# Output products of the hybrid layers by half of the columns, and the first half of the merged rows turned by a transposing transfer

**Trace summary.** The page is one execution under the profiler, slowest core; times in us unless marked ns, Lnnn a source line. Parts: engine busy times, 40 slices in busy tenths (PEclk is TensorE's granted clock), DMA queues, the critical chain, the costliest instruction groups (busy, mean ns, idle before and its releaser), DMA issues.

```text
span 1279.4 us, 17875 instructions
## 1 busy us (share of the span) xinstructions
PE 1273.8 (100%) x7124; PEld 1080.9 (84%) x7124; DVE 903.1 (71%) x1032; ACT 764.8 (60%) x1008; POOL 87.1 (7%) x77
## 2 busy tenths in 40 slices
PE   9999999999999999999999999999999999999999
PEld 7888888987778888888888999888888889998887
DVE  6577556687978755557668578966876767688575
ACT  6676545568746566645766765654467667556441
POOL 0000000000001000000343000000012620000000
PEclk9999999999999999999999999999999999999999
DMA  9676637542476876654565666576657565558562
GB/s 343 236 286 230 216 109 250 166 126 78 142 246 206 272 224 208 205 186 147 179 201 164 198 183 196 173 224 180 199 181 230 153 217 190 158 157 231 181 197 82
DMA packets 119298, 248.03 MB, mean 194 GB/s; under 512 B 62000, under 2 KB 62128, under 8 KB 119088
## 3 DMA queue, kind: packets, MB, share of 16 engines
q1 hardware_dynamic: 116400, 238.06, 58.1%
q10 hardware_dynamic: 2816, 8.84, 2.0%
HBM read 232.19 MB, written 1.05 MB: 182 GB/s over the span
## 4 chain that ended last, share of the span: by engine, by line
PE 92%; DVE 4%; ACT 2%; DMA 1%; issue 1%; POOL 0%; SPq 0%; ACTq 0%; another core or an unknown queue 0%; POOLq 0%; DVEq 0%
PE psum L2064 23%; PE psum L2085 23%; PE psum L2065 23%; PE psum L2070 5%; PE psum L2117 5%; PE psum L2071 5%; PE psum L2132 3%; PE psum L2263 2%; DMA raw<-weights 1%; PE psum L2517 1%; DVE w_lo L1295 1%; PE psum L2363 1%; PE psum L2503 0%; ACT w_hi L678 0%; DVE y_lo L1295 0%
## 5 line engine op out<-in xcount | busy, mean ns | idle before, releaser
L1295 DVE TENSOR_TENSOR w_lo<-raw,w_hi 128x1024 fp32r<-128x1024 f32 x219 | 265.3, 1221 | 136.0 <-ACT w_hi L678 134.5
L678 ACT ACTIVATE w_hi<-raw 128x1024 fp32r<-128x1024 f32 x219 | 229.4, 1055 | 137.7 <-PE psum L2085 90.6
L2064 PE MATMUL psum<-w_hi,x_hi 128*128 128x512 f32 x552 | 217.6, 394 | 0.3 <-ACT w_hi L678 0.3
L2065 PE MATMUL psum<-w_hi,x_lo 128*128 128x512 f32 x552 | 214.7, 389 | 0.0
L1295 DVE TENSOR_TENSOR y_lo<-raw,y_hi 128x1024 fp32r<-128x1024 f32 x139 | 168.8, 1221 | 59.0 <-ACT y_hi L678 58.1
L678 ACT ACTIVATE y_hi<-raw 128x1024 fp32r<-128x1024 f32 x139 | 146.2, 1055 | 71.8 <-PE psum L2085 37.6
L2085 PE MATMUL psum<-w_lo,x_hi 128*128 128x512 f32 x552 | 170.0, 389 | 0.0
L2064 PE MATMUL psum<-y_hi,x_hi 128*128 128x512 f32 (+1 forms) x376 | 148.0, 394 | 0.0
L2065 PE MATMUL psum<-y_hi,x_lo 128*128 128x512 f32 (+1 forms) x376 | 146.3, 389 | 0.0
L2064 PEld LDWEIGHTS psum<-w_hi,x_hi 128*128 128x128 f32 x552 | 103.8, 188 | 23.6 <-issue 2.6
L2085 PEld LDWEIGHTS psum<-w_lo,x_hi 128*128 128x128 f32 x552 | 103.7, 188 | 21.7 <-DVE w_lo L1295 0.4
(11 more groups left out here) (225 smaller groups left out, 2306.4 us busy)
## 6 DMA issues: line engine op xcount, KB each, us to landing
raw<-weights SPq DMA_DIRECT2D x406, 512.0 KB, 4.3
probs<-weights SPq DMA_DIRECT2D x8, 512.0 KB, 5.3
probs_t<-weights SPq DMA_DIRECT2D x8, 512.0 KB, 5.5
arena<-gains ACTq DMA_DIRECT2D x7, 512.0 KB, 4.5
arena<-gate_bias ACTq DMA_DIRECT2D x2, 1536.0 KB, 7.7
norm<-x_feat SPq DMA_DIRECT2D x4, 256.0 KB, 5.5
res<-x SPq DMA_DIRECT2D x2, 512.0 KB, 8.3
arena<-lru_w ACTq DMA_DIRECT2D x1, 1024.0 KB, 5.2
```

The source lines that it names most:

```text
L678: act.activation(slot(t)[0], raw_place(t), ACT.Copy).then_inc(hi_ready, 1)
L1295: dve.tensor_tensor(lo, raw_place(t), hi.bitcast(F32), ALU.subtract).then_inc(lo_ready, 1)
L2064: pe.matmul(out_, l_hi, r_hi, start=start, stop=False, skip_group_check=skip)
L2065: pe.matmul(out_, l_lo, r_hi, start=False, stop=False, skip_group_check=skip)
```

**Starting point.**

- median of 3 runs: 1280.6 us
- profiled execution: 1281.22 us
- its span in the trace: 1279.4 us
- TensorE matmul busy (PE): 1273.8 us (100%)
- VectorE busy (DVE): 903.1 us (71%)
- ScalarE busy (ACT): 764.8 us (60%)
- mean DMA rate: 194 GB/s
- chain that ended last: PE 92%, DVE 4%, ACT 2%, DMA 1%

**Task.**

```python
    g_a, g_b, g_c = jnp.split(jax.nn.sigmoid(gate_pre + b_gate), N_BRANCH, axis=-1)
    merged = g_a * (y_a @ w_out_a) + g_b * (y_b @ w_out_b) + g_c * (y_c @ w_out_c)
    return x + merged @ w_o
```

**Change tried.** The twelve tiles of the output products are now ordered by half of the columns first and by product second, on the host, on TensorE and on VectorE, so the first half of `merged2` is complete after six of the twelve tiles. This half is packed by ScalarE (`merged_pack`), turned by a transposing transfer that SyncE issues ahead of the load of tile 107 of the layer, and joined by VectorE (`merged_join`) into `probs_t`, from where the high and low parts are made. TensorE turns the second half only, as before. Two of the four-block spaces of `y1` that later weight tiles borrow come free two and four tiles later.

```diff
--- before.py
+++ after.py
@@ -98,7 +98,7 @@
     for layer in range(LAYERS):
         at, after = layer_at(layer), layer_at(layer + 1)
         wins += [(4, at + 19, after + 8, at + 15), (5, at + 107, after + 88, at + 103),
-                 (6, at + 103, after + 51, at + 99), (7, at + 103, after + 56, at + 95)]
+                 (6, at + 103, after + 51, at + 101), (7, at + 103, after + 56, at + 99)]
     return wins
 
 
@@ -392,10 +392,16 @@
 
         def unit_count(u, l):
 
-            return At(u + 1, l, UNITS_LAYER)
-
+            return At(u + 1, l, UNITS_LAYER + 1)
+
+        def merged_job(l):
+
+            return unit_count(UNITS_LAYER, l)
+
+        MERGED_SWAP_AT = 107
         UNIT_SWAPS = {At(LAYER_AT, l, LAYER_TILES) + 52 + 15 * u // 4: unit_count(u, l)
                       for l in range(LAYERS) for u in range(UNITS_LAYER)}
+        UNIT_SWAPS.update({At(LAYER_AT, l, LAYER_TILES) + MERGED_SWAP_AT: merged_job(l) for l in range(LAYERS)})
 
         def by_word(v):
 
@@ -1104,6 +1110,16 @@
                         act.wait_ge(lora_turned, At(1, l, 1))
                     act.activation(z, pair(fill_of(1 + j)), ACT.Copy).then_inc(act_freed, 1)
 
+                def merged_pack():
+
+                    act.wait_ge(merged_ready, At(4, l, 4))
+                    act.wait_ge(probs_joined, merged_job(l) - 1)
+                    words = merged2.bitcast(U16).rearrange("p t (h f s w) -> p h w t f s", h=2, s=P, w=2)
+                    dst = planes.rearrange("p (w f t s) -> p w t f s", w=2, f=4, t=TOK)
+                    for w in range(2):
+                        ins = act.activation(dst[:, w], words[:, 0, w], ACT.Copy)
+                    ins.then_inc(probs_packed, 1)
+
                 def dil_square(j):
 
                     z = norm[:, (j + 1) % 2, :].rearrange("p (t n) -> p t n", t=TOK)
@@ -1223,6 +1239,8 @@
                     refill(t + 3)
                     if 0 <= u < UNITS_LAYER:
                         probs_pack(u)
+                    if c == LAYER_CHUNKS + 1:
+                        merged_pack()
                     if c == 21:
                         act.wait_ge(values_read, At(4, l, 4))
                         bank_copies(y2_hi, 0, y_feat.rearrange("p f s -> p (f s)"), 0.5, heads_hi)
@@ -1261,11 +1279,11 @@
                 refill(t)
                 refill(t + 1)
                 refill(t + 2)
-                act.wait_ge(merged_turned, At(3, l, 2))
-                bank_copies(x_hi, 0, wide(4, 1024), 0.5, merged_hi)
+                act.wait_ge(probs_joined, merged_job(l))
+                bank_copies(x_hi, 0, probs_t, 0.5, merged_hi)
                 refill(t + 3)
                 refill(t + 4)
-                act.wait_ge(merged_turned, At(4, l, 2))
+                act.wait_ge(merged_turned, At(3, l, 1))
                 bank_copies(x_hi, 4, second_half(fill_of(LAYER_CHUNKS) + 4), 0.5, merged_hi)
                 refill(t + 5)
                 if l + 1 < LAYERS:
@@ -1842,15 +1860,16 @@
                     dve.tensor_tensor(v, v, sum_recip[:, lo:lo + n].unsqueeze(2).broadcast_to([P, n, 1024 // n]),
                                       ALU.mult).then_inc(probs_normed, 1)
 
-                def add_product(m, h):
+                def add_product(k):
+
+                    h, m = divmod(k, 3)
+                    fill = fill_of(LAYER_CHUNKS) + k
+                    dve.wait_ge(gate_squashed, At(2 * m + h + 1, l, GATE_CHUNKS))
 
                     part = slice(h * 512, (h + 1) * 512)
-                    dve.wait_ge(gate_squashed, At(2 * m + h + 1, l, GATE_CHUNKS))
-                    fill = fill_of(LAYER_CHUNKS) + 2 * m + h
+                    gated(merged2[:, :, part] if m == 0 else merge_tmp2, ga_t[:, m, :, part], fill).then_inc(dve_freed, 1)
                     if m == 0:
-                        gated(merged2[:, :, part], ga_t[:, 0, :, part], fill).then_inc(dve_freed, 1)
                         return
-                    gated(merge_tmp2, ga_t[:, m, :, part], fill).then_inc(dve_freed, 1)
                     dve.wait_ge(*freed(fill, l))
                     if m == 1:
                         step.link(dve.tensor_tensor(merged2[:, :, part], merged2[:, :, part], merge_tmp2, ALU.add))
@@ -1858,6 +1877,11 @@
                     for n in range(0, 512, 256):
                         half = merged2[:, :, h * 512 + n:h * 512 + n + 256]
                         dve.tensor_tensor(half, half, merge_tmp2[:, :, n:n + 256], ALU.add).then_inc(merged_ready, 1)
+
+                def merged_join():
+
+                    dve.wait_ge(probs_swapped, 16 * merged_job(l))
+                    dve.tensor_copy(by_word(probs_t.bitcast(U16)), by_plane(swapped)).then_inc(probs_joined, 1)
 
                 UB = len(UNITS1)
 
@@ -1909,7 +1933,7 @@
                         dve.sem_inc(dve_freed, 1)
                     if c == 23:
                         dve.wait_ge(weights_used, t)
-                        add_product(0, 1)
+                        add_product(1)
                     if 4 <= c <= 7:
                         dil_sum(c - 2)
                     if 0 <= u < UNITS_LAYER:
@@ -1970,7 +1994,7 @@
                     if c in (22, 23):
 
                         dve.wait_ge(weights_used, (t + 2))
-                        add_product(c - 22, 0)
+                        add_product(2 * (c - 22))
                     refill(t + 3)
                     if c == 21:
                         bank_rests(y2_lo, y2_hi, 0, y_feat.rearrange("p f s -> p (f s)"), 0.5, heads_hi, At(6, l, 4),
@@ -2019,16 +2043,17 @@
 
                 t = chunk_at(base, LAYER_CHUNKS + 2)
                 dve.wait_ge(weights_used, t)
-                add_product(1, 1)
+                add_product(3)
                 refill(t, 1)
+                merged_join()
                 dve.wait_ge(weights_used, t + 2)
-                add_product(2, 0)
+                add_product(4)
                 refill(t + 1)
-                bank_rests(x_lo, x_hi, 0, wide(4, 1024), 0.5, merged_hi, At(4, l, 4), merged_lo)
+                bank_rests(x_lo, x_hi, 0, probs_t, 0.5, merged_hi, At(4, l, 4), merged_lo)
                 refill(t + 2)
                 refill(t + 3)
                 dve.wait_ge(weights_used, t + 4)
-                add_product(2, 1)
+                add_product(5)
                 refill(t + 4)
                 bank_rests(x_lo, x_hi, 4, second_half(fill_of(LAYER_CHUNKS) + 4), 0.5, merged_hi, At(6, l, 4),
                            merged_lo)
@@ -2607,36 +2632,33 @@
                         dense(t + 6, (y2_hi[:, 6:, :], y2_lo[:, 6:, :]), (0,), 1024,
                               lambda tok, n0, n1: wide(4 + 2 * tok, 1024)[:, n0:n1], True, True)
 
-                def turn_merged(half):
-
-                    out_ = second_half(fill_of(LAYER_CHUNKS) + 4) if half else wide(4, 1024)
+                def turn_merged():
+
+                    out_ = second_half(fill_of(LAYER_CHUNKS) + 4)
                     for f in range(4):
                         if f % 2 == 0:
-                            pe.wait_ge(merged_ready, At(3 + 2 * half + f // 2, l, 4))
+                            pe.wait_ge(merged_ready, At(5 + f // 2, l, 4))
                         for tok in range(TOK):
-                            ins = turn(out_[:, f * SEQ + tok * P:f * SEQ + (tok + 1) * P],
-                                       merged2[:, tok, (4 * half + f) * P:(4 * half + f + 1) * P])
+                            ins = turn(out_[:, f * SEQ + tok * P:f * SEQ + (tok + 1) * P], merged2[:, tok, (4 + f) * P:(5 + f) * P])
                     ins.then_inc(merged_turned, 1)
 
 
-                for m in range(3):
-                    t = chunk_at(base, LAYER_CHUNKS + m)
-                    xs = ((y1_hi, y1_lo), (y1_hi[:, 4:, :], y1_lo[:, 4:, :]), (y2_hi, y2_lo))[m]
-                    if m == 0:
-                        pe.wait_ge(ya_lo, At(1, l, 1))
-                    if m == 1:
-                        pe.wait_ge(heads_lo, At(6, l, 4))
-                    for h in range(2):
-                        fill = fill_of(LAYER_CHUNKS) + 2 * m + h
+                for h in range(2):
+                    for m in range(3):
+                        t = chunk_at(base, LAYER_CHUNKS) + 6 * h + 2 * m
+                        xs = ((y1_hi, y1_lo), (y1_hi[:, 4:, :], y1_lo[:, 4:, :]), (y2_hi, y2_lo))[m]
+                        if h == 0 and m == 0:
+                            pe.wait_ge(ya_lo, At(1, l, 1))
+                        if h == 0 and m == 1:
+                            pe.wait_ge(heads_lo, At(6, l, 4))
+                        fill = fill_of(LAYER_CHUNKS) + 3 * h + m
                         fill_ready(fill, l)
                         for q in range(2):
-                            if m == 2 and h == 0:
+                            if h == 0 and m == 2:
                                 pe.wait_ge(heads_lo, At(7 + q, l, 4))
-                            dense(t + (2 * h + q), xs, (2 * q, 2 * q + 1), 512,
```

(11 more changed lines are left out.)

**Effect.** Slower: a run takes 0.58% more time than it did.

The changed kernel takes 1288.09 us (median of 4 runs, 1287.92 to 1288.59) beside 1280.77 us for the kernel before (4 runs, 1280.23 to 1281.06). The ratio is 1.0058 with a 95% interval of 1.0041 to 1.0076: slower by 7.3 us, and above the range of the prediction.

The account below looks back on a forecast made before the run. TensorE, busy for the whole span, was taken to bound the kernel, VectorE close behind. The terms, 1280.6 - 1.7 + 2 x 1.35, gave 1281.6 us; the forecast was 1281.4 us, between 1278.6 and 1284.4 us.

Parts of the forecast that it names:

- 1.7 us of turns saved on TensorE: Turns of the first half of the merged rows leave TensorE in both layers: 1.7 us saved, at most 0.2 us more.
- about 1.35 us lost in each layer: Join on VectorE in each layer's tail: adds 1.35 us, so each layer gives back its gain and perhaps 0.5 us more.
- the merged half would be complete at 1241.0 us and packed at 1243: First half in the second layer: merged at about 1241.0 us, packed at 1243, landed at 1246.7, joined at 1248.1.
- the wait for the transfer: VectorE, standing in order ahead of the join, waits some 1.5 us for a landing 3.7 us after its issue.
- The rests of the first half: VectorE's rests of x behind the join: about 1 us later than before, whose end lay near 1253.1 us.
- the reorder: Output products: only reordered, their number stays; the first half's last product done after six tiles, not ten.
- an addition of 1.2 us: VectorE in the tail: one addition of 1.2 us moves ahead into idle time, against the join and its wait.
- the second half: Second half of the merged rows, behind the first: also late by about 1 us.

**Why the prediction was wrong.**

The prediction was that the time stays within 0.2%, at 1281.4 us: 1.7 us of turns saved on TensorE, and about 1.35 us lost in each layer because the rests (the low parts of the turned merged rows, which VectorE makes) come late behind the join, which adds up to 1281.6 us. Measured were 1288.09 us, outside its range of 1278.6 to 1284.4 us.

**The main cause.** At the end of a layer VectorE, not TensorE, sets the time, and the change burdens VectorE there in two ways. The new order of the output products alone, with both halves turned by TensorE at the old places, took 1283.75 us against 1280.78: 3.0 us. The transfer and its join in the place of those turns cost the other 4.3 us (1288.09 against 1283.75). VectorE takes its work in program order, and the changed kernel makes it stand idle for the landing of the transposing transfer, 2.7 us in the first layer and 3.0 us in the second, with two weight tiles behind whose low parts it could have made. With nothing moved but these two low parts, to a place ahead of that wait, the kernel took 1283.62 us and not 1288.09: 4.4 of the 7.3 us come back.

The idle time is not all the transfer's own. With the new order and no transfer VectorE was idle for 2.69 us at the same place, for tiles on TensorE, and the landing in the second layer came 1.15 us after the time at which TensorE would have let it go on. With the join of 1.22 us the fifth of the six gated products, which stands next, is 2.37 us late. This lateness was still 2.30 us when the two low parts stood ahead of the wait; what they gave back is work that no longer stood behind it. The Trainium skill, "Trainium Architecture — The Big Picture", section "Inside one NeuronCore", says that each engine runs an instruction stream of its own and meets the others only through semaphores. The trace agrees: nothing behind the join started until the landing at 1251.7 us.

**Right: which engine, and which path.** The prediction named VectorE as close to full in the tail and the join in its order as the thing that makes the rests late. It said that the merged half would be complete at 1241.0 us and packed at 1243; the end of the second layer is entered 3.45 us later than before, and with this taken off, 1241.0 and 1243.1 were measured. The turns of the first half are gone from TensorE: it has 16 matmuls fewer, 7108 against 7124.

**Wrong in size: the wait for the transfer.** It was put at some 1.5 us, from the median landing of 3.7 us. The new transfers took 4.88 us in the first layer and 5.15 us in the second, each with an issue of over 2.8 us on SyncE where the others have a median of 1.6. The wait was 3.0 us in the second layer. The rests of the first half came 2.4 us late (1257.72 - 3.45 = 1254.27 against 1251.86) and not 1 us. Why these two transfers took longer than the median was not tested.

**Wrong: what the new order does to the weight tiles.** The prediction put the reorder at nothing, and even counted an addition of 1.2 us as moved into idle time. The addition did move, from behind the fourth gated product, but VectorE is idle there anyway. And by halves of the columns `y_a` is read until the eighth tile and not the fourth, so its space, which is lent to later weight tiles, comes free four tiles later and the weight tile that went there is split later. VectorE, allowed one low part at that place, spends it on this tile and has five of them behind the fifth gated product where it had four. Of the 3.0 us that the new order costs by itself, 1.6 us are this low part: with one low part let ahead besides, the kernel took 1282.13 us. The remaining 1.4 us go with the order that is left, in which the sixth gated product of the second layer is 0.63 us late, 0.49 us of it a gap ahead of the rests.

**Wrong: the second half.** Of the second half of the merged rows, too, the prediction took the delay to be about 1 us. Its last gated product was 3.83 us late in the second layer: 2.37 us from the landing and join, and 1.46 us from the longer work behind, of which 1.14 us is the extra low part.

**What it wasn't.** Neither the pack on ScalarE nor the place of the transfer in the queue of the weight loads: with both present and the result unused, the kernel took 1285.51 us, and without them, in the same order, 1285.55. With the two low parts ahead of the join, taking one more low part, that of a later weight tile, out from ahead of the last additions didn't help either (1283.44 against 1283.62 us), as it then stood ahead of the rests of the second half. The 2.7 to 2.9 us that are left with the low parts ahead of the join were not taken further apart by a run. The trace of the second layer adds them up so: the fifth gated product 2.30 us late behind landing and join, less 1.14 us for one low part fewer behind it than before the change (three and four), and 0.46 us of waiting for ScalarE, which makes 1.62 us where 1.64 were measured at the sixth. No run had the join at no cost.

**What to carry to other kernels.**

Work moved off the busiest engine pays only if the engine that feeds it has room in that very stretch: VectorE was busy for 71% of the span before the change, but for 98% of the 24 us in which the second layer makes and splits its merged rows (1237.3 to 1261.3 us), and a saving of 0.87 us on TensorE in each layer became a loss of 3.7. In this kernel the wait for the transfer belonged behind all the work that was ready, and the longest landing in the trace before (5.4 us) was nearer to what came (4.9 and 5.2) than the median of 3.7. When the order of products changes, follow also the buffers that come free later, and which of the queued work then moves behind a wait.

**What the runs showed of the hardware.**

After the wait of 2.48 us for the rests in the second layer of the changed kernel, TensorE's granted clock stayed at its upper level for about 1 us of matmuls, and then fell to the lower one for 3.4 us. Stretches of the changed kernel (us; busy of PE, PEld, DVE, ACT and POOL; clock, DMA share, GB/s):

```profile
1255.90:1258.40 2.50, 0.08 (x1) 0.00 (x0) 2.50 (x4) 0.00 (x0) 0.00 (x0) 1.00 0.30 39
1258.40:1259.50 1.10, 1.04 (x5) 0.86 (x6) 1.10 (x3) 0.00 (x0) 0.00 (x0) 1.00 0.82 335
1259.50:1262.90 3.40, 3.40 (x10) 2.65 (x9) 3.22 (x4) 1.20 (x2) 0.00 (x0) 0.52 0.90 247
```

The lower level is 1.2 GHz of 2.4: a 512-column matmul then starts 0.43 us after the one before it and not 0.23. The Trainium skill, "TensorE: Matmul & The Clock Gate", section "Part 1: The HAM clock gate", names these two levels, and the trace agrees. A wait of 2.21 us at the same place in the first layer had no such fall. The fall costs 3.4 x (1 - 0.52) = 1.6 us of products, yet nothing shows that it cost this kernel time: TensorE would have waited for the last additions of VectorE in any case (the first of these ended at 1264.55 us, and the turns that need it started at 1264.60), and of the four runs those with a mean clock of 0.999 and 0.997 took 1288.59 and 1288.08 us, those with 1.0 took 1288.09 and 1287.92. In the kernel with the new order and a transfer whose result is unused, the profiled run had a mean clock of 0.997 and took 1288.71 us, 3.1 us above the slowest of its other three. Its profile shows a mean granted clock of 0.63 from 918 to 922 us and again from 1265 to 1268 us, so part of each stretch is at the lower level, behind waits of 1.8 us for the last additions. The difference fits a fall that no later wait hides; that was not tested by itself.
